# Hybrid decoder layer, FFN down projection: 44 passes instead of 47, later partial sums added by VectorE from PSUM and by GpSimd arithmetic in turn

## The edit

The windows are cut anew, into 44 passes (6 for the pairs 0 to 3, 5 for 4 to 7). Round 0 is as before (8 passes by ACT's copies). The 36 later ones alternate: the 1st, 3rd, ... (18 in all, `STAGED`) are copied to the stage by ACT and added by GpSimd with two `tensor_tensor` instructions (1152 and 864 elements per partition) in place of transfers; 16 and the last two (18, `BY_VE`) are added by VE straight from PSUM with seven instructions of 288 elements. `add_stage` is gone. `combine(2)` is made by GpSimd, `combine(3)` takes the place of `combine(6)` in the tail. The order of the output tiles in the tail, the places of a few sums of squares, and the loads of `h` for the residual (10 transfers become 7) follow.

```diff
-WINDOWS = ((2, 3, 4, 3, 5, 4), (2, 3, 5, 3, 4, 4), (2, 3, 4, 5, 4, 3), (2, 4, 4, 5, 3, 3), (3, 4, 4, 4, 3, 3),
-           (3, 3, 5, 4, 3, 3), (4, 4, 3, 5, 3, 2), (4, 4, 4, 4, 5))
+WINDOWS = ((2, 3, 4, 5, 3, 4), (2, 4, 4, 4, 3, 4), (2, 5, 3, 5, 3, 3), (2, 5, 4, 4, 3, 3), (3, 5, 4, 4, 5),
+           (3, 5, 4, 4, 5), (4, 5, 4, 3, 5), (5, 4, 4, 3, 5))
...
-LAST_TILES = (14, 15) + tuple(range(14))
-
-BY_VE = (len(PASSES) - 2, len(PASSES) - 1)
-STAGED = [p for p, (r, j, first, stop) in enumerate(PASSES) if r and p not in BY_VE]
-BY_DMA, VE_ADDED = STAGED[0::2], STAGED[1::2]
-ADDED_AT = {END_STEP[p] // 2 + 1: p for p in VE_ADDED}
+LAST_TILES = tuple(range(8, 16)) + tuple(range(8))
+
+LATER = [p for p, (r, j, first, stop) in enumerate(PASSES) if r]
+BY_VE = LATER[1:-3:2] + LATER[-2:]
+STAGED = [p for p in LATER if p not in BY_VE]
...
-            for p in BY_DMA:
+            for p in STAGED:
                 j = PASSES[p][1]
                 for half, (first, stop) in enumerate(((0, M_SPLIT), (M_SPLIT, 7))):
                     pool.wait_ge(*product_out(p, stop - 1))
-                    for before in added_before(p):
-                        pool.wait_ge(*stage_added(before, half))
-                    pool.dma_start(m_of(j, first, stop), m_stage[:, first * HALF:stop * HALF], accum_op=ALU.add)\
-                        .then_inc(m_acc[half], 16)
+                    pool.wait_ge(*added_before(p, half))
+                    m = m_of(j, first, stop)
+                    nc.gpsimd.tensor_tensor(m, m, m_stage[:, first * HALF:stop * HALF], ALU.add).then_inc(m_acc[half], 1)
+
+            def combine(j):
...
+            combine(2)
...
-                        if q in (0, M_SPLIT):
-                            act.wait_ge(*(stage_added(STAGED[before - 1], q // M_SPLIT) if before else (op_low, G_OPS0 + 1)))
+                        if q in (0, M_SPLIT):
+                            act.wait_ge(*((m_acc[q // M_SPLIT], before) if before else (op_low, G_OPS0 + 1)))
...
             def take_pass(p):
 
                 j = PASSES[p][1]
-                for before in added_before(p):
-                    for half in range(2):
-                        ve.wait_ge(*stage_added(before, half))
+                for half in range(2):
+                    ve.wait_ge(*added_before(p, half))
...
-                added = ADDED_AT.get(w - WUNITS)
-                if added is not None:
-                    add_stage(added, 0)
...
-                for j in combined_at.get(w, ()):
-                    if w >= ALL_UNITS - 1:
-                        settle()
-                    combine(j)
+                if w in combined_at:
+                    combine(combined_at[w])
+                if w == ALL_UNITS - 1:
+                    tail_lows(2)
...
-            take_pass(BY_VE[1])
-            tail_lows(2)
+            take_pass(BY_VE[-1])
...
-                    combine(6)
+                    combine(3)
```

More of the change, by code:

```diff
@@ L383, in build @@
         H_FIRST = 10
-        fsum, fsum_v = A(2016 * 7, 576), A(0, 576)
-        fsq = [A(2016 * (1 + i), 576) for i in range(3)] + [w_sum_b[:, 0:576]]
+        fsum, fsum_v = A(2016 * 4, 576), A(2016 * 5, 576)
+        fsq = [A(2016 * i, 576) for i in (6, 7, 0)] + [w_sum_b[:, 0:576]]
         const_in = sem("const_in")
@@ L446, in build @@
         block_in.append(sem("block_in4"))
+        pool_step = sem("pool_step")
         m_acc = [sem("m_acc0"), sem("m_acc1")]
@@ L484, in product_out, with added, added_before @@
             if p in BY_VE:
[L485 to L496, removed]
+                return taken, DOWN_TAKEN0 + 7 * BY_VE.index(p) + q + 1
+            return part_out, FT - STD + 7 * (p - sum(i < p for i in BY_VE)) + q + 1
+        def added(p, half):
+            if p in STAGED:
+                return m_acc[half], STAGED.index(p) + 1
+            return product_out(p, M_SPLIT - 1 if half == 0 else 6)
+        def added_before(p, half):
+            return added([i for i in range(p) if PASSES[i][1] == PASSES[p][1]][-1], half)
         HALF_TILES = 4
@@ L544, in build @@
         TAIL_FREED, H_FREED = (WUNITS + LAST_USE[kp] // 2 for kp in (16, 17))
-        combined_at = {min(WUNITS + END_STEP[p] // 2 + 3, ALL_UNITS - 1): (j,) for j, p in enumerate(LAST_PASS)
-                       if p not in BY_VE}
-        combined_at[ALL_UNITS - 1] = (5, 4)
+        combined_at = {min(WUNITS + END_STEP[p] // 2 + 3, ALL_UNITS - 1): j for j, p in enumerate(LAST_PASS)
+                       if p not in BY_VE[-2:]}
         L = BATCHES - LATE_B
@@ L685, in _ @@
                 square_sum(0, kt)
-            pool.wait_ge(h_back, 160)
+            pool.wait_ge(h_back, 112)
             adds = [kt for kt in range(KT) if kt not in VE_ADDS[0]]
@@ L1324, in _ @@
                     h_load(1, 3)
-                if w > H_FREED and w - H_FREED - 1 < 7:
+                if w > H_FREED:
                     act.wait_ge(units_done, W_UNIT0 + H_FREED + 1)
-                    h_load(w - H_FREED + 2, w - H_FREED + 3)
+                    first = 3 + 2 * (w - H_FREED - 1)
+                    h_load(first, min(first + 2, H_FIRST))
                 if conv and u == 0:
@@ L2823, in take_pass @@
                     tt_op(m, bank(7 * p + q), m, ALU.add).then_inc(taken, 1)
[L2825 to L2832, removed]
-                tt_op(m, m_stage[:, first * HALF:stop * HALF], m, ALU.add).then_inc(taken, 1)
             def combine(j):
@@ L2838, in combine @@
                 m = m_of(j).rearrange("p (n t) -> p n t", n=7)
-                if p in BY_VE:
-                    ve.wait_ge(*product_out(p, 6))
-                else:
-                    for half in range(2):
-                        ve.wait_ge(*stage_added(p, half))
+                for half in range(2):
+                    ve.wait_ge(*added(p, half))
                 own(tt_op(m[:, 2:4], m[:, 2:4], m[:, 0:1].broadcast_to([P, 2, HALF]), ALU.add))
@@ L2959, in _ @@
                     g_third(kp, g_second_step)
-                if added is not None:
-                    add_stage(added, 1)
                 if conv and u < 2:
@@ L3013, in _ @@
                 if e == 6:
-                    combine(6)
+                    combine(3)
                     settle()
+                if e == 11:
+                    ve.wait_ge(pool_step, 5)
                 n, kt = divmod(e - 1, KT)
```

17 lines of the change are left out of this document (15 added, 2 removed).

## The computation

```python
h = x + rmsnorm(mix(rmsnorm(x, n_mix_pre)) @ w_out, n_mix_post)     # GLA and SSD heads
u = causal_conv3(rmsnorm(h, n_ffn_pre) @ ffn_w_in)                  # 2048 -> 2 * 5632
a, b = split(u)
y = h + rmsnorm((silu(a) * b) @ ffn_w_out, n_ffn_post)              # 5632 -> 2048
```

## Baseline

| | us |
|---|---|
| median of 3 runs (lowest, highest) | 2520.68 (2518.03, 2522.0) |
| the profiled execution | 2520.21 |
| its span, first to last instruction | 2518.4 |
| PE busy / DVE busy / ACT busy / POOL busy | 2445.3 / 1875.0 / 1099.0 / 424.9 |
| from unit 12's start (2030.8) to the end of unit 68 (2361.3) | 330.5 |
| from there to the end of unit 83 (2453.2) | 91.9 |
| from there until PE goes on with the tail (2462.3) | 9.1 |
| the tail, to the end | 56.1 |

### Profiler output for the unedited kernel

One profiled execution on the slowest core, in us unless ns is written; L12 is line 12 of the kernel. 1 busy time (PEld: TensorE's weight loads), 2 busy tenths in 40 slices (PEclk: granted clock), 3 DMA queues, 4 the chain that ended last, 5 costly groups with the idle time before them and its releaser, 6 DMA issues.

```text
span 2518.4 us, 48870 instructions
## 1 busy us (share of the span) xinstructions
PE 2445.3 (97%) x20078; PEld 2411.2 (96%) x20078; DVE 1875.0 (74%) x2820; ACT 1099.0 (44%) x1702; POOL 424.9 (17%) x246
## 2 busy tenths in 40 slices
PE   7999999999999999989999999999999999999996
PEld 7999999999999999989999999999999999999995
DVE  6544545766146258898888898888899897798887
ACT  5332222433224235444444444444444665555542
POOL 3333222433223344000000000000000000000005
PEclk9999999999999999999999999999999999999997
DMA  5222227622273424233333333333333465656663
GB/s 177 89 82 90 81 93 265 235 75 68 94 270 119 154 71 152 87 101 104 107 107 109 114 113 104 107 107 109 113 114 120 139 162 159 170 143 174 167 175 110
DMA packets 103246, 322.96 MB, mean 128 GB/s; under 512 B 11120, under 2 KB 15856, under 8 KB 102144
## 3 DMA queue, kind: packets, MB, share of 16 engines
q1 hardware_dynamic: 58336, 211.84, 26.6%
q10 hardware_dynamic: 39232, 88.60, 9.9%
q0 software_dynamic: 5472, 19.61, 4.5%
HBM read 255.77 MB, written 44.62 MB: 119 GB/s over the span
## 4 chain that ended last, share of the span: by engine, by line
PE 64%; issue 15%; DVE 10%; POOL 4%; DMA 4%; ACT 2%; POOLq 0%; ACTq 0%; DVEq 0%; SPq 0%
PE psum_proj L1412 10%; PE psum_proj L1913 7%; PE psum_proj L1915 7%; PE psum_proj L1914 7%; PE psum_work L1913 7%; PE psum_work L1915 7%; PE psum_work L1914 7%; PE psum_proj L1414 5%; POOL w_lo L609 4%; DMA raw<-in_weights_dram 3%; PE psum_work L1412 1%; DVE w_lo L2567 1%; PE psum_work L1414 1%; DVE arena L2833 1%; DVE arena L2483 1%
## 5 line engine op out<-in xcount | busy, mean ns | idle before, releaser
L1412 PE MATMUL psum_proj<-x_hi,w_hi 128*128 128x288 f32 (+2 forms) x1696 | 510.7, 301 | 15.0 <-DVE x_lo L2064 12.9
L1412 PE MATMUL psum_proj<-x_lo,w_hi 128*128 128x288 f32 (+2 forms) x1696 | 500.9, 295 | 0.0
L1414 PE MATMUL psum_proj<-x_hi,w_lo 128*128 128x288 f32 (+2 forms) x1696 | 500.6, 295 | 0.0
L609 POOL TENSOR_TENSOR w_lo<-raw,w_hi 128x1024 fp32r<-128x1024 f32 x128 | 321.6, 2515 | 619.1 <-ACT w_hi L705 619.1
L705 ACT ACTIVATE w_hi<-raw 128x1024 fp32r<-128x1024 f32 x138 | 145.2, 1056 | 484.8 <-PE psum_proj L1414 406.5
L1412 PEld LDWEIGHTS psum_proj<-x_hi,w_hi 128*128 128x128 f32 x1696 | 320.6, 189 | 22.3 <-issue 15.5
L1412 PEld LDWEIGHTS psum_proj<-x_lo,w_hi 128*128 128x128 f32 x1696 | 319.8, 189 | 2.7 <-issue 1.9
L1414 PEld LDWEIGHTS psum_proj<-x_hi,w_lo 128*128 128x128 f32 x1696 | 319.5, 188 | 0.0
L666 POOL DMA_DIRECT2D arena<-m_stage x38 | 32.9, 869 | 1425.3 <-ACT m_stage L1241 1424.6
L1913 PE MATMUL psum_proj<-ops_a,w_hi 128*128 128x288 f32 x808 | 241.5, 299 | 15.3 <-DVE arena L2823 9.1
L1915 PE MATMUL psum_proj<-ops_a,w_lo 128*128 128x288 f32 x808 | 240.0, 297 | 0.0
(11 more groups left out here) (463 smaller groups left out, 6836.2 us busy)
## 6 DMA issues: line engine op xcount, KB each, us to landing
raw<-in_weights_dram SPq DMA_DIRECT2D x386, 512.0 KB, 3.6
g_spill<-x_flat ACTq DMA_DIRECT2D x44, 288.0 KB, 2.1
arena<-m_stage POOLq DMA_DIRECT2D x19, 576.0 KB, 5.6
x_flat<-g_spill ACTq DMA_DIRECT2D x17, 576.0 KB, 6.0
arena<-m_stage POOLq DMA_DIRECT2D x19, 432.0 KB, 8.4
spill<-tail ACTq DMA_DIRECT2D x24, 288.0 KB, 2.1
arena<-in_xT_dram SPq DMA_DIRECT2D x4, 1152.0 KB, 10.6
y_spill<-arena ACTq DMA_DIRECT2D x4, 1152.0 KB, 4.9
```

Source lines behind the costliest of these rows:

```text
L609: nc.gpsimd.tensor_tensor(w_lo[:, slot], raw[:, r], w_hi[:, slot].bitcast(F32), ALU.subtract).then_inc(lo_ready, 1)
L1412: nc.tensor.matmul(banks[:, n, 0:b - a], w_hi[:, slot, k], (hi, lo)[part][:, a:b], start=first and part == 0, stop=False)
L1414: mm = nc.tensor.matmul(banks[:, n, 0:b - a], w_lo[:, slot, k], hi[:, a:b], start=False, stop=last)
```

## Expected

VE becomes the bound, PE's 400 us no longer: 361.1 own work + 73.8 hold + 3.7 combine(2) + 16 idle gives 455 us against 431.5; 1 us off the tail, so 2543 us, case range 2526 to 2577, overall 2515 to 2590.

## Measured

Change in run time: +1.1%.

| | before | after |
|---|---|---|
| median (lowest, highest), us | 2521.34 (2518.03, 2523.03), 4 runs | 2547.7 (2544.19, 2549.13), 4 runs |
| ratio, 95% interval | | 1.011 [1.0096, 1.0124] |
| profiled execution, its span | 2520.21, 2518.4 | 2544.19, 2542.4 |
| unit 12 to the end of unit 68 | 330.5 | 350.5 |
| units 69 to 83 | 91.9 | 98.9 |

The kernel became 26 us slower by the medians, 24 by the two profiled executions. All of it lies where the two kinds of adding stand: +20.0 in units 12 to 68, +7.0 in units 69 to 83, -3.2 in the gap before the tail. The stretch of the prediction's sum, unit 12 to PE's going on with the tail, took 455.4 us (2031.0 to 2486.36) in place of 431.5.

The account below looks back on a forecast made before the run.

Parts of the forecast that it names:

- VE's own work: Unit 12 to the tail: VE's own instructions stay about unchanged, 362.4 us before and 361.1 after.
- The hold: GpSimd's adds block VE's two-input SBUF operations: 4.1 us per pass, 73.8 for 18 passes, plus 3.7 for combine(2).
- The idle time: Unit 12 to the tail: 16 us of VE's 69 us idle time stays, bounds 5 and 40.
- The weights: VE's 43 us of waits for weights, laid to accumulating transfers, go with them; a little may stay.
- The gap: PE's pause before the tail shrinks from 9.1 to 5 to 7 us, with 1.8 us less VE work ahead.
- The 1 us off the tail: In the tail: TensorE may need less of the lower clock behind the shorter gap, saving 1 us.
- Rival (a): Projection: GpSimd's adds don't hold VE as much, freed DMA engines bring a gain; 2495 us, chance 0.13.
- point of decision: The faster rival decides from a VE loss of 2.8 us per pass, against the 4.1 forecast.
- Rival (b): Passes that PE waits for over some 2 us also bring the lower clock: 2565 to 2600 us, chance 0.20.
- Rival (c): Stage: ACT must still wait to refill it; given nothing, as GpSimd needs 4.65 us and staged passes come 22 apart.
- The places of the greatest losses: Units 58 to 68 (three-step passes) and 77 to 82 (combine and two staged passes) should be slowest.
- the other signs: VE's operations stretched to 2 or 3 us, VE over 95% busy, PE waiting for weight parts and L2841, DMA share down.

Follow-up runs that it names:

- e3: Changed kernel with GpSimd's stage adds cut to 32 elements each, all waits kept (outputs wrong): 2510.63 us, ratio 0.9966 to the kernel before.
- e2: Kernel before with its 19 pairs of accumulating transfers replaced by GpSimd adds, all else kept: 2542.05 us, ratio 1.0099.
- e1: Changed kernel with accumulating transfers put back in place of GpSimd's stage adds, all else kept: 2525.79 us, ratio 1.0028 to the kernel before.
- e7: Kernel before with only the new windows, tail tile order and loads of h; transfers and add_stage stay: 2532.67 us, ratio 1.0044.
- e5: Changed kernel with only GpSimd's first add (1152 elements) kept, the second cut to 32 (outputs wrong): 2523.09 us, ratio 1.0013 to the kernel before.
- e6: Changed kernel with each of GpSimd's 36 stage adds made twice (outputs wrong): 2619.63 us, ratio 1.0392 to the kernel before.

## Afterwards

### Why the prediction was right, point by point

**The forecast.** 2543 was forecast, 2547.7 measured, 4.7 over; against the profiled execution, for which the sum was made, 2542 and 2544.2. The stretch was to take 455 us and took 455.4. That closeness is partly luck, as the next two points show.

**VE's own work** was put at 361.1 us in the stretch. In e3 VE is busy 363.2 us up to unit 83 and 5.1 in the gap. VE's operations are 4.1 us longer than undisturbed beside GpSimd's `combine(2)`, and 1.5 us beside the 36 short adds (0.04 us each). Without that, 362.7 are left. So the instruction counts and lengths were right within 2 us.

**The hold** was put at 4.1 us per pass, 77.5 with `combine(2)`. VE's busy time in the stretch was 431.1 (334.26 + 90.97 + 5.53, and 0.4 from 2486.0 until PE goes on), so 70.0: 7 less. The direct sum gives 67.2 for the passes, 3.7 each, and 4.1 for `combine(2)`. The step itself was too low where VE works (4.2 to 4.4): in the earlier trace rows 0.6 us of GpSimd's add had passed when VE's operation began, at the pass shown above 0.1. And it left out that VE would be idle beside the adds at five passes. The 4.65 per pass that the prediction worked out from the Trainium skill's whole-instruction rule lies about as far above those 13 passes as its own 4.1 lies below, and further from the mean.

**The idle time** of VE was put at 16 us and was 24.2 (455.36 - 431.12): 8 more. The two errors cancel, and in part they are the same thing seen twice: at the five passes VE stood idle for 11.4 us beside GpSimd's adds, where it would have been held. The terms were VE's waits for ACT's input parts (7.4, forecast 5), for ACT's copies of weights (6), for PE at its takes (4.1), for weights (3.7). The 10.6 us that the forecast halved are of the whole projection; in the stretch itself the kernel before has 5.0, so this term grew where it was said to fall.

**The weights** no longer come late: 3.7 us of 43, and e2 has 3.5 for `w_sum_b` without any other edit. In both VE is held and comes later itself. e3 and e1 are the fair pair, with about the same work for VE (363 and 361 us), the same windows, and no hold to speak of: without transfers VE waits 7.3 us for weights, with them 15.3, and for inputs read back from memory nothing against 12.4. So the transfers make what VE loads late; how much of the 43 us of the kernel before was theirs is not measured so cleanly.

**The gap** was to be 5 to 7 us: 5.9. The number is right, its reason (one `combine` less and one `tail_lows` more ahead of the last take) at best a part of it: e7 keeps both `combine` there and has a gap of 3.8. In every setting the new windows take 5 us off the gap; how much of that is the one `combine` less and how much that VE comes to its last row earlier against PE, no run separates. Two `tail_lows` took 4.20 us just ahead of it in place of 2.4, beside GpSimd's `combine(2)`. The 1 us off the tail did not come (56.0 against 56.1): the clock behind the gap is 0.77 in both.

**Rival (a)**, 2495 with no hold: e3 shows what that would be, 2510.6. It was mis-sized by 15 us. Of these 9 lie in the stretch (419.0 us in e3, 410 forecast: PE paused 8.5 us in place of 5 up to unit 83 and was busy 405 in place of 400) and 3 in the tail (55.7 against 53); the rest lies ahead of unit 12 and between executions. Its point of decision was also too high. It had 2.8 us of loss per pass; e5, with 1.9 us (34.2 in all, summed over VE's operations as above), already stands 1.7 us over before. On a straight line from e3 to e5 the point lies at some 1.6.

**Rival (b)**, lateness at double cost, did not come: PE's busy time grew by 3 us (411.8 against 408.8) for 24 us more of pauses, and the clock was 1.00 from unit 12 to 68, where I find 15 pauses between 1.5 and 2.8 us (from one matmul's start to the next one's). e6 has it: 41 us of slow matmuls on 85 us of pauses, the half on top that the rival reckoned with. There thirteen pauses were 3 to 7 us long. So its mechanism is real, but the pauses of this change didn't bring it; its condition, pauses over some 2 us, isn't the whole of it, as the last section shows.

**Rival (c)** did not occur: PE's waits for the stage copies are 15.3 us against 13.2, none over 1.8 us, and ACT never waits for GpSimd ahead of them. In the kernel before ACT did wait for the transfers to free the stage, 6.9 us in four places. The longest, 3.5 us at 2365.4, stands ahead of the copy that PE's pause of 2.6 us there waits for. The prediction put all of PE's waits for ACT down to late weights.

**The windows** had no price of their own in the prediction beyond where lateness would fall. They had one, from -4 to +11 us by what stands beside them. This is the one term that was left out, and it happened to be small in the change as a whole. The places of the greatest losses were in the main as forecast: of units 59 to 67 six lost 1.9 to 2.0 us each, 69 lost 6.0, 79 to 83 8.1 together. Unit 58 lost nothing, and 69 was late for an input pair (4.2 of PE's 8.0 us behind L2822), which the prediction did not name there. Of the other signs, no wait of PE is put down to VE's weight parts.

### What to carry to other kernels

Work given to GpSimd is not free for VE when both read from SBUF: price it at nearly its full length for each time that it runs beside a busy VE, and compare with what VE would need itself; here 2.24 us of VE's adds became 3.7 of standing still. An accumulating transfer has its price too, in late loads for the engine that is nearly full; so try how many of them the kernel bears before replacing them all (half of them, with the last combines moved, gave 10 us). And an engine that is nearly full swallows most of the first part of an added cost and passes on nearly all of the last (11 of 30 us, then 72 of 78), so a small trial doesn't scale.

### What the runs showed of the hardware

- GpSimd's adds grow beside VE as VE's do beside GpSimd: the 864-element add took 2.09 us at best and 2.67 on average, while VE lost 4.2 to 4.4 us to a pair.
- Of TensorE's clock: it fell to the lower level (1.2 GHz) behind a pause in one kernel and stayed at the upper one (2.4 GHz) behind a longer pause in the other. The first row is of the kernel before, behind a pause of PE from 2116.6 to 2118.8 (2.3 us from one matmul's start to the next one's); the second of the kernel after, behind one from 2060.2 to 2062.9 (2.8 us). In the same 3.4 us PE did 17 matmuls there and 26 here. So the length of a single pause did not decide alone, and what did is open.

```profile
2118.90:2122.30 3.40, 3.40 (x17) 3.40 (x18) 3.37 (x5) 2.92 (x8) 1.72 (x2) 0.61 0.78 221
...
2063.00:2066.40 3.40, 3.40 (x26) 3.40 (x27) 2.02 (x4) 2.80 (x8) 1.10 (x1) 1.00 0.29 63
```
